# The expert stage of a two-block transformer kernel: next expert's gate chunks issued by ScalarE instead of SyncE

### What is the reference?

```python
def hierarchical_moe(h, w_rg, b_rg, w_re, b_re, w1, w3, w2):
    ...
    h_pad = h_pad.reshape(n_blocks, MOE_BLOCK, D)          # MOE_BLOCK = 128

    def expert_block(args):
        xb, e = args
        return jnp.dot(jax.nn.silu(jnp.dot(xb, w1[e])) * jnp.dot(xb, w3[e]), w2[e])

    y_pad = lax.map(expert_block, (h_pad, block_e)).reshape(P, D)
    ...
    return jnp.sum(y_assign * weights[:, :, None], axis=1)
```

### Which lines change?

`load_expert` takes the engine that issues. In the fixed rounds SyncE no longer issues gate chunks; ScalarE issues both gate chunks of block b+1 after the Silu of round b, for rounds 1 to 30. The two rounds that depend on the data keep the order of before.

```diff
-        def load_expert(sp, e, c, s):
+        def load_expert(eng, e, c, s):
...
-            sp.dma_start(m_raw[s][:], w.rearrange("e (p k) n -> p (e k n)", p=P)).then_inc(m_in[s], 16)
+            eng.dma_start(m_raw[s][:], w.rearrange("e (p k) n -> p (e k n)", p=P)).then_inc(m_in[s], 16)
...
                 def round_of(b, e, before):
                     for i in range(2):
-                        load(e, GATE_C + i, b, i - 2)
-                    for i in range(2):
                         load(e, UP_C + i, b, i)
...
+                def next_gate(b):
+                    for i in range(2):
+                        act.wait_ge(m_used, seen(b, i - 2))
+                        load_expert(act, b + 1, GATE_C + i, (i - 2) % MS)
+
...
-                def round_of(b, up=-5):
+                def round_of(b, up=-5, more=False):
...
                     gate(b, -1)
+                    if more:
+                        next_gate(b)
...
-                round_of(1, -3)
-                with act.Fori(2, NE) as b:
-                    round_of(b)
+                round_of(1, -3, more=True)
+                with act.Fori(2, NE - 1) as b:
+                    round_of(b, more=True)
+                round_of(NE - 1)
```

### What did one profiled run look like?

How to read it: one execution, slowest core, us unless ns; L and a number is a source line. 1 busy time by engine, 2 the same in 40 slices (tenths; PEclk the granted TensorE clock), 3 DMA queues, 4 the chain that set the end, 5 groups by cost and what they waited for, 6 DMA issues and landing times. The chain is left out here.

```text
span 2039.2 us, 24005 instructions
## 1 busy us (share of the span) xinstructions
PE 1944.0 (95%) x8903; PEld 1575.7 (77%) x8903; DVE 1350.8 (66%) x1421; ACT 892.6 (44%) x973; POOL 518.3 (25%) x266
## 2 busy tenths in 40 slices
PE   7998899999999999999999999999999999999992
PEld 6877787888888888768887686877887878888881
DVE  5438857657665577543054563747988989999994
ACT  2224334322323450231002213226877878888873
POOL 3520014000000005515653553610222222222222
PEclk8999999999999989999999999989999999999996
DMA  5311103656543221243236261332999999999994
GB/s 172 110 62 63 34 22 112 198 179 208 189 167 104 93 91 62 80 179 103 83 103 227 65 265 42 107 135 89 371 367 371 361 359 370 378 381 381 369 350 155
DMA packets 115307, 385.38 MB, mean 189 GB/s; under 512 B 21845, under 2 KB 24196, under 8 KB 88734
## 3 DMA queue, kind: packets, MB, share of 16 engines
q1 hardware_dynamic: 98800, 349.88, 47.6%
q10 hardware_dynamic: 10382, 25.42, 3.9%
q0 software_dynamic: 6048, 9.03, 1.3%
HBM read 353.49 MB, written 43.79 MB: 195 GB/s over the span
## 5 line engine op out<-in xcount | busy, mean ns | idle before, releaser
L2917 DVE TENSOR_TENSOR m_lo<-m_raw,m_hi 128x2048 fp32r<-128x2048 f32 x200 | 449.0, 2283 | 11.8 <-ACT m_hi L2845 11.4
L2845 ACT ACTIVATE m_hi<-m_raw 128x2048 fp32r<-128x2048 f32 x200 | 383.1, 1921 | 104.9 <-DMA m_raw<-in_w_exp_gate_dram 69.1
L264 PE MATMUL ps<-xhi,whi 128*128 128x512 f32 x936 | 375.2, 401 | 10.0 <-DVE xlo L461 6.1
L266 PE MATMUL ps<-xhi,wlo 128*128 128x512 f32 x936 | 366.4, 391 | 0.0
L265 PE MATMUL ps<-xlo,whi 128*128 128x512 f32 x936 | 366.2, 391 | 0.0
L241 POOL TENSOR_SCALAR whi<-raw 128x2048 fp32r<-128x2048 f32 (+1 forms) x55 | 104.1, 1893 | 865.5 <-PE ps L266 727.7
L243 POOL TENSOR_TENSOR wlo<-raw,whi 128x2048 fp32r<-128x2048 f32 (+1 forms) x55 | 254.6, 4629 | 4.6
L264 PE MATMUL ps<-m_hi,xt_hi 128*128 128x512 f32 x544 | 218.6, 402 | 6.6 <-DVE xt_lo L2922 5.3
L264 PEld LDWEIGHTS ps<-xhi,whi 128*128 128x128 f32 x936 | 176.9, 189 | 51.9 <-issue 12.2
L265 PE MATMUL ps<-m_lo,xt_hi 128*128 128x512 f32 x544 | 215.6, 396 | 0.0
L266 PE MATMUL ps<-m_hi,xt_lo 128*128 128x512 f32 x544 | 214.1, 394 | 0.0
(11 more groups left out here) (472 smaller groups left out, 3081.6 us busy)
## 6 DMA issues: line engine op xcount, KB each, us to landing
m_raw<-in_w_exp_gate_dram SPq DMA_DIRECT2D x68, 1024.0 KB, 5.5
m_raw<-in_w_exp_up_dram SPq DMA_DIRECT2D x68, 1024.0 KB, 6.0
m_raw<-in_w_exp_down_dram SPq DMA_DIRECT2D x68, 1024.0 KB, 5.2
raw<-in_w_in_dram SPq DMA_DIRECT2D x42, 1024.0 KB, 5.2
ada_w<-in_w_ada_dram ACTq DMA_DIRECT2D x48, 512.0 KB, 4.3
y_rows<-xhi SPq DMA_DIRECT2D x39, 512.0 KB, 10.7
raw<-in_w_up_dram SPq DMA_DIRECT2D x16, 1024.0 KB, 5.7
raw<-in_w_down_dram SPq DMA_DIRECT2D x16, 1024.0 KB, 5.1
```

Of the source, the lines that this page charges most:

```text
L264: nc.tensor.matmul(o, lh, rh, start=start, stop=False)
L266: return nc.tensor.matmul(o, ll, rh, start=False, stop=stop)
L2845: nc.scalar.activation(m_hi[s][:], m_raw[s][:], ACT.Copy).then_inc(m_split, 1)
L2917: nc.vector.tensor_tensor(m_lo[s][:], m_raw[s][:], m_hi[s][:].bitcast(F32), ALU.subtract).then_inc(m_low, 1)
```

### How fast was the old version?

| what | value |
|---|---|
| time, median of 3 runs (lowest, highest) | 2043.34 us (2040.38, 2046.5) |
| the profiled execution's own time, its span | 2041.01 us, 2039.2 us |
| mean granted TensorE clock | 0.976 |
| busy share of the span: PE, DVE, ACT, POOL | 95%, 66%, 44%, 25% |
| loads of gate, up and down chunks | 68 each of 1024 KB, all in SyncE's queue |
| ScalarE's copies `m_hi` (L2845) | 200, mean 1921 ns |
| VectorE's subtractions `m_lo` (L2917) | 200, mean 2283 ns |

### What happened to the run time?

The kernel now needs 4.2% more time.

The changed kernel takes 2129.16 us, median of 4 runs (2126.41 to 2134.34), against 2041.86 us for the kernel before, timed beside it. The ratio is 1.0416 (95% interval 1.0386 to 1.0447): slower by about 87 us.

A forecast was written before the change was run, and what follows sets the result against it. The prediction took a loop on ScalarE alone to bound the expert rounds: 14.0 + 10 - 1.9 + 0.5 = 22.6 us, 5.5 more than now. Over 30 rounds that is +165 us, giving 2207 us, range 2138 to 2270.

The forecast's parts named there:

- The mechanism of the loss: Expert stage, ScalarE: gate loads issued behind the Silu leave it nothing else to do until they land; 5.5 us more a round.
- The delay: Gate issues in ScalarE's program: moved behind the Silu that begins at 1708.23, the first goes out about 4 us later.
- The loop: Expert rounds, on ScalarE alone: 14.0 us work + 10 landing - 1.9 overlapped copy + 0.5 issue and handover = 22.6 us.
- the 0.5 us of handover: Term of ScalarE's round: about 0.5 us for issue and handover, added to its work and the landing.
- The landing: Both gate chunks in flight on the DMA engines: 10 us taken, between 8 alone and about 12 with equal sharing.
- The round of before: Expert round in the kernel before: 17.1 us, the distance between two gate chunk issues at 1704.78 and 1721.89.
- The bound of 8: Landing of both gate chunks if the gate queue had the DMA engines to itself: 8 us, giving +105 us in all.
- The strongest way to the other side: Expert stage: second queue overlaps transfers better, landing hides, TensorE's idle vanishes; about 2037 us; within 0.3% 0.03, faster 0.03.

### Why the prediction had the direction right and the size wrong

**The mechanism of the loss: right.** The prediction said that gate loads moved behind the Silu go out too late, that ScalarE has nothing else to do until they land, and that the landing, hidden before, now stands in the round. The traces show it: the mean waits of ScalarE for a round's two gate chunks went from 1.08 and 1.08 us to 4.15 and 2.01 us, and a round from 17.34 to 20.26 us. In 30 rounds that is the measured loss: 2129.16 us against 2041.86. With the loads still in ScalarE's queue, but each issued as soon as its own slot was free, the kernel took 2047.89 us, no different from before. So the late issue of the gate pair is the main cause: without it the second queue costs nothing, and on top of it the second queue makes the loss about twice as large (below).

**The delay: about right for the first chunk, overlooked for the second.** The prediction put the first issue about 4 us later. Measured against the end of the gate product it moved by 2.8 us, from 2.54 us ahead to 0.26 behind. The second issue moved by only about 0.6 us (from 0.17 us behind the product's end to 0.78): in the kernel before it already went out 2.7 us behind the first, which the entry of two issues merged into one hides. It is the second chunk that is on the path, and what made it late is its landing: from its own issue 6.1 us before and 8.6 after. With the pair equally late in SyncE's one queue it was 7.5 us, so 1.4 us come with the first chunk, now right in front of it instead of 2.7 us ahead, and 1.1 us with the up chunks in a second queue.

**The loop: the step that failed.** The prediction closed it "on ScalarE alone", all of its work and the landing one behind the other, 22.6 us a round. It took for granted that a DMA behind the Silu in ScalarE's program goes out after the Silu has run. It doesn't: the issue follows the end of TensorE's gate product by 0.26 us in each of the 29 rounds from 2 to 30. In 18 of them it started over half a microsecond ahead of that Silu, while ScalarE was still in a down copy; in the other 11, those whose gate product ran in part at the 1.2 GHz level, the Silu itself waited for the product. The loop that binds runs through TensorE: 0.26 to the issue, 9.14 to the second copy, 1.82 for it, 2.53 over `xt_hi` and `xt_lo`, 6.58 for the next gate product, 20.33 us in all against 20.26 measured. With 12 idle transposes put into TensorE's wait, and nothing changed for ScalarE, the mean product fell to 5.96 us and the round to 19.74 us. With the measured landing in place of its own, the prediction's loop would still give 14.0 + 9.1 - 1.9 + 0.5 = 21.7 us, 1.4 too much; in 30 rounds that is 43 us. The terms that are too much are about the Silu's 0.58 us and the 0.5 us of handover, put ahead of an issue that went out 0.48 us before the Silu began on average.

**The landing: mis-sized.** The prediction took 10 us for both chunks, between 8 (nothing else in flight) and 12 (equal sharing with the up chunks). Measured, 9.14 us; 0.9 us in 30 rounds are 26 us. The round of before, read from one pair of issues as 17.1 us, was 17.34 on average, another 7 us. With the loop's 43 us these are 76 of the 78 us by which 2207 lay too high. The bound of 8 was good: with the gate pair equally late but in SyncE's one queue, ahead of the up chunks, it was 8.05 us; with two queues and the up loads held until the first gate chunk was in, 8.04 us. Sharing in full was not reached; the up chunks go out one by one, 2.8 and 5.5 us behind the first gate chunk.

**Where the 87 us went.** The late issue by itself, in one queue, costs 39 us (2084.3 us against 2045.01). Holding the up loads back in the changed kernel gives back 38 us (2091.25 us): that is what two queues cost once the gate pair is late, as the up chunks are then no longer behind it in one line. The other 10 us are the 7 by which 2091.25 lies above 2084.3, with overlapping intervals, and 3 by which the kernel before differed between the two sets of runs.

The prediction had no term for the clock, and the clock's share lies within these sums. The gate product ran in part at the 1.2 GHz level in 12 of 28 rounds: ten of them took 7.25 to 7.41 us, two 8.4 and 8.6, the others 5.84. With the up loads held back it was 4 of 28 rounds, so that of the 1.45 us by which the round fell there, about 1.1 are the landing (9.14 to 8.04) and the rest a shorter product (6.58 to 6.06). Filling TensorE's wait alone gave 10 us by medians (2118.96 us), with overlapping intervals.

The Trainium skill, "DMA: Bandwidth & Descriptors", section "Issuing engines are not separate DMA queues", says that DMAs of the scalar and sync engines end on the same 16 DMA engines and interleave. The runs agree: 9.14 us with up chunks in flight from the other queue, 8.04 us without. The Trainium skill, "TensorE: Matmul & The Clock Gate", section "Wait — 56ns, not 53.3ns?", gives 426.7 ns from start to start for 512 columns on a cold array (1.2 GHz) and 215.7 ns on a warm one (2.4 GHz). The trace agrees with the first, 0.43 us; at the full clock this kernel's matmuls start every 0.23 us, and there the measurement decides.

**The strongest way to the other side** was that two queues overlap better and the landing hides: 2037 us. The landing does hide when the issue is early, but even then nothing was won (1.0011, 0.9982 to 1.004): TensorE and the DMA engines were already full in the kernel before (100 us of 100, and a share of 0.99).

### What carries over to other kernels?

A load's place in an engine's program matters through what it has to wait for: write down the loop from slot free to slot free again, with every engine on it, and add up each candidate loop before choosing one. Of a pair of chunks that are used together the last one to land counts; here it was delayed both by the chunk moved to just in front of it and by less urgent chunks in a second queue beside it, which one queue would have kept behind it. If a load has to be issued from a compute engine, put it where its slot comes free, between two other instructions, and not behind the one that happens to come last in the round.

### What did the runs show of the hardware?

- A DMA in ScalarE's program does not wait for the compute ahead of it to run: in the changed kernel it started up to 0.96 us before the Silu that precedes it, 0.26 us after the product that both of them wait for.
- TensorE waited 1.4 to 3.4 us ahead of each gate product of the changed kernel. In 12 of 28 rounds, after waits of 1.88 to 3.33 us, the clock was at the 1.2 GHz level from the first matmuls or fell to it within six of them, and the product took 1.4 to 2.8 us longer; in the other 16, after waits of 1.41 to 3.35 us, it stayed at 2.4 GHz. With 12 transposes of 128x128, 1.47 us in all, put into the wait, 2 such rounds were left.
- Two DMA queues gave no more than one: 8.04 and 8.05 us for the same pair of 1 MB chunks, with the up loads held behind it or queued behind it. With the up loads issued at nearly the same times but in another queue than the pair, it took 9.14 us.
